# A transformer block with a gated delta rule: where the feed-forward gate is applied, and how the down weights become bf16

## The edit

`gate_f` is kept in f32 in SBUF (`gate_f`, copied once by ScalarE in the step "keep" at the start of the last preceding block). Each down tile is multiplied with it in PSUM and then added to `X`: two VectorE instructions with a semaphore wait between them where there was one. The fold steps are left for `w_out` alone (8 instead of 30). The 22 row tiles of `w_down` are cast by GpSimd's DMAs as the others are (70 casts instead of 48), spread anew over the blocks by `share`, the last 14 of them in the first own block. To make room for `gate_f`, `base16` now lies on top of `lane_M`, so the load of `lane_M` waits for the last reader of `base16`.

```diff
-        base16 = carve(128, BF, 16)
+        base16 = lane_M[:].rearrange("p (a b) -> p a b", a=16)
+        gate_f = arena[:, aoff[0]:aoff[0] + 1024]
...
-        NFOLD = 30
-        NCAST = 48
+        NFOLD = 8
+        NCAST = 70
...
-        share = [2, 9, 6, 5, 5, 6, 6, 5, 4] if nblk_pre == 8 else [4] * nblk_pre + [NCAST - 4 * nblk_pre]
+        share = [2, 9, 6, 5, 6, 8, 9, 11, 14] if nblk_pre == 8 else [6] * nblk_pre + [NCAST - 6 * nblk_pre]
...
-                    load(("d", b, hf, G), wdn_src(hf, G), "fold", lambda b=b, hf=hf, G=G: fd_mm.at(b, hf, G, 3))
+                    load(("d", b, hf, G), wdn_src(hf, G), cast_d, lambda b=b, hf=hf, G=G: fd_mm.at(b, hf, G, 3))
...
-                    rest = proj_rest(b) if b == LP else []
+                    rest = [("keep", 1)] + proj_rest(b) if b == LP else []
...
                 if b:
-                    sp.wait_ge(*lane_dve.at(b - 1, 8, 1))
+                    sp.wait_ge(*T16_dve.at(b - 1, 3))
...
-                if i < 24:
+                if i >= 48:
+                    rows = slice((i - 48) * P, (i - 47) * P)
+                    pool.dma_start(out=wdn_bf[rows, :], in_=w_dn_d[rows, :]).then_inc(*cast_d.dma())
+                elif i < 24:
...
-                if i < 8:
-                    op = dve.scalar_tensor_tensor(out=dst, in0=src, scalar=prm[:, c_gmix + i:c_gmix + i + 1], in1=gates[:, 0, :],
-                                                  op0=ALU.mult, op1=ALU.mult)
-                else:
-                    op = dve.tensor_tensor(out=dst, in0=src, in1=gates[:, 1, :], op=ALU.mult)
-                op.then_inc(*fold_dve.tick(i))
+                dve.scalar_tensor_tensor(out=dst, in0=src, scalar=prm[:, c_gmix + i:c_gmix + i + 1], in1=gates[:, 0, :],
+                                         op0=ALU.mult, op1=ALU.mult).then_inc(*fold_dve.tick(i))
...
-                dve.tensor_tensor(out=X[:, tt, cols], in0=psk(("fd", b, hf, tt))[:], in1=X[:, tt, cols], op=ALU.add
-                                  ).then_inc(*x2_dve.tick(b, hf, tt))
+                dve.wait_ge(*keep_act.at())
+                down = psk(("fd", b, hf, tt))[:]
+                dve.tensor_tensor(out=down, in0=down, in1=gate_f[:, cols], op=ALU.mult).then_inc(*xg_dve.tick(b, hf, tt))
+                dve.wait_ge(*xg_dve.at(b, hf, tt))
+                dve.tensor_tensor(out=X[:, tt, cols], in0=down, in1=X[:, tt, cols], op=ALU.add).then_inc(*x2_dve.tick(b, hf, tt))
...
+            def keep(i):
+                act.wait_ge(*bc_dve.at(7))
+                act.wait_ge(*bc_mm.at(NADA - 1))
+                act.activation(out=gate_f, in_=gates[:, i, :], func=AF.Copy).then_inc(*keep_act.tick())
```

More of the change, by code:

```diff
@@ L210, in emit @@
         osq = Erow
-        assert aoff[0] <= 29248, aoff[0]
+        assert aoff[0] <= 29248 and gate_f.shape[1] == 1024, aoff[0]
         def ada_stage(jid):
@@ L256, in emit @@
         fold_out = [ev("fold0_out"), ev("fold1_out")]
-        cast_a, cast_g = ev("cast_a"), ev("cast_g")
+        cast_a, cast_g, cast_d, keep_act, xg_dve = ev("cast_a"), ev("cast_g"), ev("cast_d"), ev("keep_act"), ev("xg_dve")
         part_mm, part_act = ev("part_mm"), ev("part_act")
@@ L904, in weights @@
                     if cast == "fold":
-                        last = 7 if src.tensor is wout_bf.tensor else NFOLD - 1
-                        sp.wait_ge(*fold_out[last % 2].at(last))
-                        sp.wait_ge(*fold_out[(last - 1) % 2].at(last - 1))
+                        sp.wait_ge(*fold_out[1].at(NFOLD - 1))
+                        sp.wait_ge(*fold_out[0].at(NFOLD - 2))
                     else:
@@ L945, in fold_rows @@
             def fold_rows(i):
-                if i < 8:
-                    return w_out_d[i * P:(i + 1) * P, :], wout_bf[i * P:(i + 1) * P, :]
-                return w_dn_d[(i - 8) * P:(i - 7) * P, :], wdn_bf[(i - 8) * P:(i - 7) * P, :]
+                return w_out_d[i * P:(i + 1) * P, :], wout_bf[i * P:(i + 1) * P, :]
             def fold(i):
@@ L1256, in fold @@
                 dve.wait_ge(*fold_in[i % 2].at(i))
-                dve.wait_ge(*bc_dve.at(5 if i < 8 else 7))
+                dve.wait_ge(*bc_dve.at(5))
                 if i > 1:
                     dve.wait_ge(*fold_out[i % 2].at(i - 2))
-                if i < 8:
-                    op = dve.scalar_tensor_tensor(out=dst, in0=src, scalar=prm[:, c_gmix + i:c_gmix + i + 1], in1=gates[:, 0, :],
-                                                  op0=ALU.mult, op1=ALU.mult)
-                else:
-                    op = dve.tensor_tensor(out=dst, in0=src, in1=gates[:, 1, :], op=ALU.mult)
-                op.then_inc(*fold_dve.tick(i))
+                dve.scalar_tensor_tensor(out=dst, in0=src, scalar=prm[:, c_gmix + i:c_gmix + i + 1], in1=gates[:, 0, :],
+                                         op0=ALU.mult, op1=ALU.mult).then_inc(*fold_dve.tick(i))
             def norm_T(b, f, kp):
@@ L1832, in final @@
                                ).then_inc(*fin_act.tick(b, tt))
-            do = {"setup": setup, "ada": ada, "norm": norm, "norm_x": norm_x, "norm_T": norm_T, "proj": proj, "conv_k": conv_k, "ksq": ksq, "conv_v": conv_v,
+            do = {"setup": setup, "ada": ada, "keep": keep, "norm": norm, "norm_x": norm_x, "norm_T": norm_T, "proj": proj, "conv_k": conv_k, "ksq": ksq, "conv_v": conv_v,
                   "k_tok": k_tok, "sumsq": sumsq, "scal0": scal0, "scal2": scal2, "decay": decay, "attn": attn_,
```

## The program it belongs to

```python
mod = c_act @ w_ada[layer] + b_ada[layer]
shift_m, scale_m, gate_m, shift_f, scale_f, gate_f = jnp.split(mod, N_MOD, axis=-1)
...
y = jnp.concatenate([ya, yb], axis=-1) @ w_out[layer]      # ya: convolution, yb: delta rule
x = x + gate_m[:, None, :] * y
h = adaln(x, g_norm_ffn[layer], shift_f, scale_f)
gt, up = jnp.split(h @ w_gate_up[layer], 2, axis=-1)
x = x + gate_f[:, None, :] * ((jax.nn.silu(gt) * up) @ w_down[layer])
```

## Where the time went without the edit

| | before |
|---|---|
| median of 3 runs | 2625.52 us (2624.17 to 2627.08) |
| the profiled execution | 2627.88 us; span of its slowest core 2626.8 us |
| busy: TensorE, VectorE, ScalarE, GpSimd | 2315.2, 1312.9, 989.7, 283.7 us |
| 440 to 540 us: TensorE and VectorE busy, granted clock, DMA share | 72.51 and 65.36 of 100 us, 0.77, 0.55 |
| 640 to 740 us: the same | 86.41 and 62.71 of 100 us, 0.93, 0.42 |
| 1400 to 1650 us: the same | 241.87 and 123.03 of 250 us, 0.99, 0.47 |
| TensorE's waits for VectorE, 1150 to 2400 us | 16.6, 7.5, 5.9, 5.3 and 2.7 us by line |
| last down product: 127 matmuls | 27.57 us |

### One profiled run, no edit

One profiled execution on the slowest core, in us unless ns is written; L12 is line 12 of the kernel. 1 busy time (PEld: TensorE's weight loads), 2 busy tenths in 40 slices (PEclk: granted clock), 3 DMA queues, 4 the chain that ended last, 5 costly groups with the idle time before them and its releaser, 6 DMA issues.

```text
span 2626.8 us, 49465 instructions; the slowest of 8 cores (2606.2 to 2626.8 us)
## 1 busy us (share of the span) xinstructions
PE 2315.2 (88%) x16120; PEld 1257.3 (48%) x16120; DVE 1312.9 (50%) x2779; ACT 989.7 (38%) x1677; POOL 283.7 (11%) x572
## 2 busy tenths in 40 slices
PE   3868877767976999999999999999999999999898
PEld 1435544545544545454454545445454544555443
DVE  1246667666557256445625553562555356345512
ACT  1545444454433632342253235225322522531221
POOL 2210000110002110110101011011101101110100
PEclk9878888778987999999999999999999999999999
DMA  9755666656513354625454453536445353634534
GB/s 215 178 137 165 163 181 168 146 127 192 132 42 93 121 146 129 192 74 163 128 171 139 153 177 91 162 113 201 126 156 165 110 163 116 201 88 145 177 116 129
DMA packets 382164, 380.32 MB, mean 145 GB/s; under 512 B 110128, under 2 KB 335664, under 8 KB 381920
## 3 DMA queue, kind: packets, MB, share of 16 engines
q1 hardware_dynamic: 371680, 355.77, 44.3%
q0 software_dynamic: 10240, 21.38, 5.6%
HBM read 364.42 MB, written 52.95 MB: 159 GB/s over the span
## 4 chain that ended last, share of the span: by engine, by line
PE 72%; DVE 9%; DMA 7%; issue 6%; ACT 3%; POOL 1%; DVEq 1%; SPq 0%; ACTq 0%; POOLq 0%
PE ps L606 34%; PE ps L881 11%; PE ps L612 4%; PE ps L852 4%; PE ps L647 3%; PE ps L595 2%; DMA ring<-w_ada 2%; PE ps L658 2%; DMA arena<-w_down 1%; PE ps L738 1%; PE ps L756 1%; PE ps L819 1%; DVE arena L1549 1%; PE ps L749 1%; DVE arena L1531 1%
## 5 line engine op out<-in xcount | busy, mean ns | idle before, releaser
L606 PE MATMUL ps<-arena,ring 128*128 128x512 bf16 x2816 | 630.8, 379 | 2.1 <-DVE arena L1277 1.6
L606 PE MATMUL ps<-h1T,ring 128*128 128x512 bf16 (+1 forms) x1888 | 429.2, 379 | 23.7 <-DVE h1T L1277 15.1
L606 PEld LDWEIGHTS ps<-arena,ring 128*128 128x128 bf16 x2816 | 269.6, 98 | 301.5 <-issue 2.6
L881 PE MATMUL ps<-ring,arena 128*128 128x512 bf16 x1408 | 339.5, 390 | 0.0
L606 PEld LDWEIGHTS ps<-h1T,ring 128*128 128x128 bf16 x1888 | 178.6, 100 | 219.7 <-issue 45.4
L1825 ACT ACTIVATE arena<-ps 128x512 f32<-128x512 f32 x176 | 104.3, 597 | 419.1 <-PE ps L606 419.0
L1599 DVE TENSOR_TENSOR arena<-ps,arena 128x512 bf16<-128x512 f32 x176 | 121.5, 691 | 237.1 <-PE ps L606 221.9
L881 PEld LDWEIGHTS ps<-ring,arena 128*128 128x128 bf16 x1408 | 135.3, 100 | 144.6 <-issue 17.5
L1485 DVE TENSOR_TENSOR arena<-ps,cmb 128x512 bf16<-128x512 f32 x192 | 131.7, 687 | 98.3 <-PE ps L738 97.0
L1054 POOL TENSOR_TENSOR st<-st,prm 128x1 f32<-128x1 f32 (+2 forms) x192 | 165.4, 861 | 28.7 <-POOL st L1108 0.9
L738 PE MATMUL ps<-arena 128*128 128x128 bf16 x768 | 83.2, 237 | 53.9 <-DVE arena L1474 39.1
(11 more groups left out here) (208 smaller groups left out, 3366.5 us busy)
## 6 DMA issues: line engine op xcount, KB each, us to landing
ring<-wgu_bf SPq DMA_DIRECT2D x80, 1024.0 KB, 7.2
ring<-win_bf SPq DMA_DIRECT2D x59, 1024.0 KB, 6.9
ring<-wdn_bf SPq DMA_DIRECT2D x32, 1024.0 KB, 6.0
xin<-x_own SPq DMA_DIRECT2D x48, 512.0 KB, 6.9
ring<-w_ada SPq DMA_DIRECT2D x10, 2048.0 KB, 11.8
xin<-x_pre SPq DMA_DIRECT2D x32, 512.0 KB, 5.9
ring<-wout_bf SPq DMA_DIRECT2D x16, 1024.0 KB, 12.3
out<-arena SPq DMA_DIRECT2D x32, 512.0 KB, 3.1
```

Of the source, the lines that this page charges most:

```text
L606: mm = pe.matmul(t[:, 0:n], lhsT=wt[:, kc, j * P:(j + 1) * P], rhs=hT[:, kc, c0:TB], start=(kc == 0), stop=(kc == 7))
L881: mm = pe.matmul(psk(("fd", b, hf, tt))[:], lhsT=actT[:, J, tt * P:(tt + 1) * P], rhs=rtile(("d", b, hf, G))[:, j, :], start=(J == 0), sto ...
```

## Expected

Preceding blocks were bound by a chain standing on `w_down` loads while TensorE waited, own blocks by TensorE, busy 96 to 97%. The sum was 2625.5 - 20 (folds) + 3 (multiplication) = 2608 us, range 2590 to 2623 us.

## Timing with the edit

Slower: a run takes 1.5% more time than it did.

| | before | after |
|---|---|---|
| median of 5 runs | 2625.52 us | 2670.39 us |
| the profiled execution, span of its slowest core | 2626.8 us | 2671.3 us |
| busy: TensorE, VectorE, ScalarE, GpSimd | 2315.2, 1312.9, 989.7, 283.7 us | 2328.6, 1331.3, 990.8, 290.0 us |
| HBM read and written | 364.42, 52.95 MB | 364.42, 52.95 MB |

The kernel became slower: 1.0151 of the time before, 95% interval 1.0125 to 1.0177. That is 40 us; between the medians lie 45 us.

A forecast was written before the change was run, and what follows sets the result against it.

The forecast's parts named there:

- The folds' removal: Preceding blocks, up to about 860 us: taking the folds of the down weights away was to gain about 20 us.
- loads of `w_down`: Preceding blocks: the chain stands 38.4 us on these loads, and about half of it was expected to be gained.
- slower landings: Preceding blocks: the same bytes move on GpSimd's queue, so part of the 38 us was to come back.
- busy 75 to 80% of most stretches: Preceding blocks, 340 to 860 us: TensorE's claimed busy share, at a granted clock of 0.77 to 0.93.
- The multiplication: Down evictions: 64 more VectorE instructions, 44 us of VectorE, of which about 3 us was to lengthen the kernel.
- VectorE sat idle before most down evictions: Down evictions: VectorE idle until TensorE, 67.2 us in all, before most of them.
- the PSUM banks would come free in time: Down groups: four evictions of 1.4 us stand against down groups of 1.3 us, then 4.7 us.
- little of it on the path: Down evictions: of the 44 us, only about 2 us over the blocks and 0.7 us at the end would count.
- behind the last product: End of the kernel: 0.7 us of added multiplication that nothing covers.
- the delay of woven operands: Recurrence: 56 woven evictions delay TensorE's next operands, 39 us, against some 15 us gained: about 2649 us; slower overall 0.10.
- the "little" of the prediction: Preceding blocks: the gain of about 20 us was to come with little help or harm from the clock.

## Review

### Why the prediction was wrong

**The main cause was not in the prediction: the change moved other steps.** The prediction took what the change removes and adds on each engine as the whole of it, and so put the order of everything else at no cost. But the steps of all engines come from one woven list, and 22 fold steps fewer in it (a fold is the step that multiplies a row tile of weights with its gate) moved one of the two modulation jobs (each takes 2 MB of weights and makes part of the shifts, scales or gates of them) in each of blocks 2 to 5 from the projections to among the convolutions and inverses. With only these jobs put back at their places, block 9, the second of the own blocks, started at 836.8 us and not at 858.5 us, 22 us earlier (18 us earlier than in a kernel with the jobs misplaced that ran on the same chip); with the whole order of before, and the casts at the places of the folds, the kernel went from 1.0151 to 1.0056 of the time before, 25 us of the 40 us lost. By the traces a job there costs time because its 2 MB load of weights, with a bias row of 512 KB, stands on SyncE's queue ahead of an input that ScalarE needs within microseconds: ScalarE waited 5.2 and 8.7 us for inputs, and TensorE for ScalarE, 17.8 us in three blocks' time where it was 4.7 us with the jobs back. No run moved the load without the job's products, so the load's part in it is read from these waits and not shown by a run of its own. The Trainium skill, DMA: Bandwidth & Descriptors, section Queues, rings and completion order, says that on each DMA engine descriptors are consumed in ring order; by that rule an engine comes to a small load only after its part of the large one ahead. A run agrees: with SyncE's wait for the bias row taken out of the changed kernel, the input was requested 3 us after the large load and landed 12.2 us later, at 349.0 us, behind the large load (346.4 us) and the bias row (347.6 us). That kernel was as slow as the changed one (1.0158), since the input then stood directly behind the two.

**The folds' removal was worth 7 us, not 20 us.** The prediction said that the chain stood for 38.4 us on loads of `w_down`, and that half of it would be gained. The direction was right as far as an interval that just reaches none can say. With the order of before and without the multiplication, what is left is the exchange of folds for casts, and this kernel took 0.9975 (0.9949 to 1.0001) of the time before. The term was mis-sized twice. The 38.4 us on the chain were not what the loads cost: with all 22 casts taken out of the preceding blocks and nothing in their place, block 9 started at 819.1 us (mean of the cores) against 835.2 us before the change, 16 us earlier. And slower landings, which the prediction had named, gave half of this back or more: with the casts at the folds' places block 9 started at 827.4 us, and at 831.5 us (four cores) in a second kernel with the same preceding blocks. The input loads landed in 5.2 us without these casts and in 7.2 us with them, the stores of the triangular matrices in 2.6 and 5.8 us (medians). The Trainium skill says on that page (DMA: Bandwidth & Descriptors, Queues, rings and completion order) that a DMA engine takes turns between the queues that have work for it; slower landings on SyncE's queue while GpSimd's is busy agree with this, but no run tells it from a limit of HBM. The prediction also read TensorE in the preceding blocks as busy 75 to 80% of most stretches; from 340 to 860 us it was 72 to 86%, and about 72% in three of five.

**The multiplication cost 20 us, not 3 us.** The prediction's argument was that VectorE sat idle before most down evictions and that the PSUM banks would come free in time. The second held: in the trace after, no matmul waited for a down eviction, and behind the last product only about 0.9 us were added, where 0.7 us were forecast. The first held in part: VectorE sat idle 67.2 us before 41 of the 64 evictions, and after the change 54.4 us before 25 of them. What failed is the step from there to "little of it on the path". VectorE works in order, and the operations queued behind an eviction are those of the recurrence, for which TensorE waits. In each own block TensorE's longest such wait grew from 3.3 to 4.2 us, that is by about one multiplication and the gap behind it, 0.7 + 0.1 us. A second cost of the same size came through SyncE's queue, which waits for VectorE's last operation on an output tile before it stores it, and only then requests the next weights: over five own blocks' time TensorE waited 6.0 us for weights (mean of the cores), and 1.5 us without the multiplication. With the multiplication left out of the changed kernel the time went from 1.0151 to 1.0076, and the own blocks' periods from 236 to 233 us. The prediction named the delay of woven operands as the strongest way to slower, at 39 us for all 56 evictions; the mechanism is right, but in each block that wait grew by one multiplication, not by eight. The last stretch, with the feed-forward of the last block, took 6 us of the 20.

**The clock took more than the "little" of the prediction in the preceding blocks, and little in the own ones.** In blocks 2 to 5 of the changed kernel TensorE waited longer, and the granted clock was 0.84 on core 0; it was 0.87 before and 0.89 with only the modulation jobs put back. The same matmuls were busy 5.7 us longer than with the jobs back. This is a part of the 25 us of the order and does not come on top. Over the own blocks' periods the mean granted clock was 0.99 before and after. The stalls there that grew from 3.3 to 4.2 us were followed by down matmuls at a granted clock of 0.53 to 0.69 before and 0.56 to 0.72 after, between the two levels of 1.2 and 2.4 GHz; the fourteen matmuls behind each took 35.6 us over seven blocks before and 34.3 us after, so the longer stall did not lengthen them. Only in the last stretch were the matmuls busy longer, by 1.8 us, at a clock of 0.96 for 0.97; this is a part of the multiplication's 20 us.

Of the 40 us, then, the order lost 25 and the multiplication 20, and the exchange of folds for casts gained 7: 25 + 20 - 7 = 38 us, and the rest lies within the intervals, which are some 9 us wide each way for the first two.

### What to carry to other kernels

Where one list of steps is woven by position, taking steps out moves all the others: compare the order of every engine's instructions before and after, and test a change first with placeholders that keep the order. An engine with idle time is not free for more work; what counts is what stands behind the new instruction in its queue, and whether another engine waits for that. Large loads that nobody needs soon should not stand ahead of small loads that somebody does.

### What the runs showed of the hardware

A 512 KB load requested 3 us behind a 2 MB load and another of 512 KB on the same queue took 12.2 us to land; requested when both had landed it took 3.2 us. Casting transfers on GpSimd's queue raised the median landing of 128 KB stores on SyncE's queue from 2.6 to 5.8 us and that of 512 KB loads from 5.2 to 7.2 us, at a DMA share of 0.49 without them and 0.61 with them. A down eviction that multiplies in place in PSUM took 694 ns, the addition from PSUM after it 692 ns: these two f32 instructions of 128 by 512 elements on VectorE, both reading PSUM, cost the same whether they wrote PSUM or SBUF. In seven of seven own blocks TensorE's granted clock was low behind a stall of 3.3 us (0.53 to 0.69 over the next fourteen matmuls of 512 columns), and a stall of 4.2 us at the same place did not make the matmuls behind it slower (0.56 to 0.72).
